# Retention scores of a hybrid block: three passes over high and low parts of q and k

## The chip, the cores and the metric

The kernel runs on one core of a Trainium2 chip. The metric is the device time of one launch in microseconds. Before the change it was 1746.51 us, the median of three runs that lie between 1746.11 and 1747.75 us.

## What is computed

The reference is a two-layer block over 528 tokens (16 meta tokens and 512 of the sequence) and 1024 channels. Layer 0 mixes a state-space group and a retention group, layer 1 a stick-breaking attention and a gated recurrence; a gated feed-forward part follows each. What the change touches is the retention group, four heads of 256 query, key and value channels:

```python
q = rotate_retnet(q.astype(f32).reshape(Bsz, T, RET_HEADS, RET_QK_DIM), pos)
k = rotate_retnet(k.astype(f32).reshape(Bsz, T, RET_HEADS, RET_QK_DIM), pos) * RET_QK_DIM ** -0.5
...
scores = jnp.einsum('bclhd,bcshd->bhcls', q, k) * decay[None, :, None]
inner = jnp.einsum('bhcls,bcshe->bclhe', scores, v)
```

The kernel doesn't cut the retention into chunks as the reference does. It computes the causal scores of all 528 tokens with all earlier ones and multiplies them by one decay table, which gives the same result.

## The kernel before

**Layout.** Activations lie with 128 channels on the partitions and the 528 tokens along the free dimension. Every large product is cut into *units*: one unit is the weights of 128 output channels against 1024 input channels, 8 blocks of 128 x 128. A unit runs on TensorE as three passes of one-pass float32 (f32r): weights high times activations high, weights high times activations low, weights low times activations high (`gemm`, the matmul at line 453). Each pass of a block covers 528 tokens in two pieces of 256 and 272 columns.

**How a unit's weights come.** SyncE loads them into one of two buffers `raw` as soon as the low part of the unit two before is done. ScalarE rounds them into `whi` (`split_hi`, line 843), VectorE takes the difference into `wlo` (`split_lo`, line 1315), and TensorE starts the unit when `lo_done` has counted it. `split_hi` waits until TensorE has finished with the `whi` buffer's last unit. VectorE takes each unit's result out of PSUM (`evacuate`, line 1347, called by `ret_tile`).

**The order around the change** is written out by hand, one program for each engine, in slots. The retention stage of head r has 8 units: two of q, two of k, two of v, two of the gate. `ret_stage(r)` on each engine runs over c = 0 to 7. In slot c TensorE multiplies unit c of head r and then does a step of the head before it (`ret_small(r - 1, c)`): at step 0 it transposes v, at step 2 it computes the scores, at step 4 the products with v, at step 5 the sums for the norm. In the same slot ScalarE runs `split_hi` for unit c + 1 (line 1032), and VectorE `split_lo` for unit c + 1 (line 1647), `ret_tile` for unit c - 1, and its share of the step: the centring and copy of v at step 1 (lines 1605 to 1618), the scores times the decay at step 3 (line 1624), the gated output at step 5, the norm at step 7. Each engine takes its instructions strictly in the order of its program; a wait holds back all that is behind it.

**Rotation.** `rotate` (lines 1590 to 1600) is six VectorE instructions over 528 columns; it writes `rq` or `rk`, float32 tensors of 128 x 2 x 528. For heads 1 to 3 it runs at the end of slot 4 (q) and of slot 6 (k) of the head's own stage. For head 0 it runs at the ends of slots 0 (q) and 1 (k) of stage 1, since the tables for it arrive only then. TensorE uses both at step 2, behind unit 2 of the following stage.

**Scores.** `causal` (line 485) computes the 1360 causal columns of a head in the six pieces of `RET_PIECES` (line 57): 288, 240, 400, 272, 144 and 16 query columns, each for one block of 128 keys (16 keys for the last piece) and for two halves of the 256 channels. The operands are float32, and the profile records each such product as two matmul instructions. The same routine serves the state-space group with `PIECES`.

**Behind the retention stages** the program goes on with the first half of layer 0's output projection. Its input, the eight tiles that are ready early, is split by `y_early` on ScalarE (line 1043) and on VectorE (lines 1683 to 1688), and TensorE takes up block k of its first unit when `ylo_done` has counted k + 1. The last head's steps 0 to 7 run behind the units of that projection.

Of the kernel before, what the change touches and what calls it, by code (L numbers as in the profile page):

```python
# [21 lines left out]
P = 128  # L22
# [147 lines left out]
def build(nc, x_h, vec_h, cst_h, dec_h, w_dt, w_ssd, w_ret, w_out0, w_fi0, w_fo0, w_l1, w_out1, w_fi1, w_fo1,  # L170
# [4 lines left out]
    with ctx:  # L175
# [30 lines left out]
        def scope():  # L206
            return ExitStack()

        with scope() as mix:
            yT = sb("yT", [P, 16, T], f32, mix)  # L210
            ub = sb("ub", [P, 2, 7 + T], f32, mix)


            qr, kr = sq, ub[:, :, 3:3 + T]
            vr = sb("vr", [P, 2, T], f32, mix)
            gr = sb("gr", [P, 2, T], f32, mix)
            with scope() as s1:
                xcv = sb("xcv", [P, 4, T], f32, s1)
                zc = sb("zc", [P, 2, T], f32, s1)
                xs = sb("xs", [P, 2, T], f32, s1)  # L220
                yb = sb("yb", [P, 2, T], f32, s1)
                dcol = sb("dcol", [P, 2 * SSD_GROUPS], f32, s1)
                x_dt = sb("x_dt", [P, NT, 256], f32, s1)
                cbs = sb("cbs", [P, CAUSAL], f32, s1)
                dec = [sb(f"dec{s}", [P, CAUSAL], f32, s1) for s in range(HPG)]
                cs_bc = sb("cs_bc", [P, HPG, T], f32, s1)
                dt_tok = sb("dt_tok", [P, NT, SSD_HEADS], f32, s1)
                ncs_tok = sb("ncs_tok", [P, NT, SSD_HEADS], f32, s1)
                dtx, dtl = (vr[0:SSD_HEADS, n, :] for n in range(2))
                csr, one_row = (gr[0:SSD_HEADS, n, :] for n in range(2))  # L230
                aexp = sb("aexp", [SSD_HEADS, 1], f32, s1)
            with scope() as s2:
                rq = sb("rq", [P, 2, T], f32, s2)
                rk = sb("rk", [P, 2, T], f32, s2)
                rt = sb("rt", [P, T], f32, s2)
                v_tok = sb("v_tok", [P, NT, 256], f32, s2)
                sdec = sb("sdec", [P, CAUSAL], f32, s2)
                osq = sb("osq", [P, 2, T], f32, s2)
                rope = sb("rope", [P, 2, T], f32, s2)
                rdec = sb("rdec", [P, RET_HEADS, T], f32, s2)  # L240
                stats = sb("stats", [P, NT, 6], f32, s2)
                mv = sb("mv", [P, NT, 2], f32, s2)
            with scope() as s3:
                qs = [sb(f"qs{s}", [P, T], f32, s3) for s in range(2)]
                ks = [sb(f"ks{s}", [P, T], f32, s3) for s in range(2)]
                q_turned, k_turned = (sb(n, [P, T], f32, s3) for n in ("q_turned", "k_turned"))
                vs, gt, xc, tr = vr[:, 0, :], vr[:, 1, :], gr[:, 0, :], gr[:, 1, :]
                ubx = ub[:, 0, 0:3 + T]
                gw = [sb(f"gw{s}", [P, 2 * P], f32, s3) for s in range(2)]
                sv_tok = [sb(f"sv_tok{s}", [P, NT, P], f32, s3) for s in range(2)]  # L250
                lbuf = sb("lbuf", [P, CAUSAL], f32, s3)
                spb = sb("spb", [P, CAUSAL], f32, s3)
                sp_hi = sb("sp_hi", [P, CAUSAL], f32r, s3)
                sp_lo = sb("sp_lo", [P, CAUSAL], f32r, s3)
                later = sb("later", [P, LATER], f32, s3)


                spare = slice(KD * P, KH * P)
                later_hi = (whi[0][:, spare], sb("later_hi", [P, 416], f32r, s3)[:], whi[1][:, spare])
                later_lo = (wlo[0][:, spare], sb("later_lo", [P, 416], f32r, s3)[:], wlo[1][:, spare])  # L260
                wts = [sb(f"wts{s}", [P, CAUSAL], f32, s3) for s in range(2)]
                lt, lb = (sb(n, [P, T], f32, s3) for n in ("lt", "lb"))
                ge, ti, la = ub[:, 1, 3:3 + T], sq[:, 0, :], sq[:, 1, :]
            with scope() as s4:
                y_hi = sb("y_hi", [P, KD, T], f32r, s4)
                y_lo = sb("y_lo", [P, KD, T], f32r, s4)
# [27 lines left out]
        def pcol(name, c=0, n=1, rows=P):  # L294
# [32 lines left out]

        tab_in, rot_done, tv_done, vtok_done, sc_done, sdec_done = (
            sem(n) for n in ("tab_in", "rot_done", "tv_done", "vtok_done", "sc_done", "sdec_done"))
        o_done, osq_done, osum_done, osums_done, oln_done, ors_done, yg_done, yret_done, gs_done = (  # L330
            sem(n) for n in ("o_done", "osq_done", "osum_done", "osums_done", "oln_done", "ors_done", "yg_done",
                             "yret_done", "gs_done"))
# [105 lines left out]
        def _(pe):  # L438
# [43 lines left out]
                                           src[:, c, P * i:P * i + SZ[i]], ident)  # L482
                ins.then_inc(done, 1)

            def causal(keys, queries, done, pieces):

                for j, q0, n, b, c0, _ in pieces:
                    for d, (kk, qq) in enumerate(zip(keys, queries)):
                        ins = pe.matmul(sp_[0:SZ[j], b, c0:c0 + n], kk[:, P * j:P * j + SZ[j]], qq[:, q0:q0 + n],  # L489
                                        start=d == 0, stop=d == len(keys) - 1)  # L490
                ins.then_inc(done, 1)

            def zeros_ahead(n):

# [24 lines left out]
            def ssd_small(g, step):  # L519

                if step == 0:
                    pe.wait_ge(silu_done, g + 1)
                    wait_count(pe, yln_done, g)
                    to_tokens(xs, 1, txs_done)
                if step == 1:
                    pe.wait_ge(xdt_done, g + 1)
                    causal([xcv[:, 2, :]], [xcv[:, 3, :]], cb_done, PIECES)
                if step in (3, 4):
                    ssd_values(g, step - 3)

# [47 lines left out]
            def ret_small(r, step):  # L578
                if step == 0:
                    wait_count(pe, yret_done, r)  # L580
                    pe.wait_ge(pair_free[(T_RET + 5) % 2], (T_RET + 5) // 2 + 1 + 4 * r)
                    to_tokens(vr, 0, tv_done)
                if step == 2:
                    pe.wait_ge(vtok_done, r + 1)
                    pe.wait_ge(rot_done, 2 * (r + 1))
                    causal([rk[:, 0, :], rk[:, 1, :]], [rq[:, 0, :], rq[:, 1, :]], sc_done, RET_PIECES)
                if step == 4:
                    pe.wait_ge(sdec_done, r + 1)
                    for c in range(2):
                        ret_values(c).then_inc(o_done, 1)  # L590
                if step == 5:
                    pe.wait_ge(yg_done, 2 * (r + 1))
                    pe.wait_ge(osum_done, r + 1)
                    for h in range(2):
                        ins = pe.matmul(sp_[:, h, 0:H2], ones, acc[:, h * H2:(h + 1) * H2], start=True, stop=True)
                    ins.then_inc(osums_done, 1)
# [240 lines left out]
        def _(act):  # L837
# [189 lines left out]
                    act.dma_start(rdec[:], dec_h).then_inc(tab_in, 16)  # L1027
            ret_gate(0, 0)

            def ret_stage(r):  # L1030
                for c in range(8):
                    split_hi(At(8, r, W_RET + c + 1))
                    if c == 0:
                        ret_gate(r - 1, 1)
                    if c == 7:
                        ret_gate(r, 0)
                    ret_small(r - 1, c)
# [271 lines left out]
        def _(ve):  # L1309
# [277 lines left out]
                    wait_count(ve, yg_done, 2 * r)  # L1587
                evacuate(At(8, r, W_RET + c), At(8, r, T_RET + c), (qr, kr, vr, gr)[c // 2][:, c % 2, :])

            def rotate(r, dst, src, last_tile, link):  # L1590
                t = At(8, r, T_RET + last_tile)
                ve.wait_ge(pair_free[t.par], t.half + 1)
                wait_count(ve, sc_done, r)
                cos, sin = rope[:, 0, :], rope[:, 1, :]
                ve.tensor_tensor(rt[:], src[:, 1, :], sin, ALU.mult)
                link(ve.tensor_tensor(dst[:, 0, :], src[:, 0, :], cos, ALU.mult))
                link(ve.tensor_tensor(dst[:, 0, :], dst[:, 0, :], rt[:], ALU.subtract))
                ve.tensor_tensor(rt[:], src[:, 1, :], cos, ALU.mult)
                link(ve.tensor_tensor(dst[:, 1, :], src[:, 0, :], sin, ALU.mult))
                ve.tensor_tensor(dst[:, 1, :], dst[:, 1, :], rt[:], ALU.add).then_inc(rot_done, 1)  # L1600

            def ret_small(r, step):
                if step == 1:
# [41 lines left out]
            def ret_stage(r):  # L1645
                for c in range(8):
                    split_lo(At(8, r, W_RET + c + 1))
                    if c == 0:
                        ret_tile(r - 1, 7)
                        if isinstance(r, int) and r == 1:  # L1650
                            rotate(0, rq, qr, 1, ch.link)
                    else:
                        ret_tile(r, c - 1)
                    ret_small(r - 1, c)
                    if c == 1 and isinstance(r, int) and r == 1:
                        ve.wait_ge(rot_done, 1)
                        rotate(0, rk, kr, 3, ch.link)
                    if c == 4:
                        rotate(r, rq, qr, 1, ch.link)
                    if c == 6:  # L1660
                        rotate(r, rk, kr, 3, ch.link)

            for c in range(8):
                ssd_slot(SSD_GROUPS - 1, c, At(8, 0, W_RET + c + 1),
# [431 lines left out]
```

## Time and profile before

| | before |
|---|---|
| median of 3 runs | 1746.51 us (1746.11 to 1747.75) |
| span of the profiled execution, first to last instruction | 1744.8 us |
| TensorE matmul busy | 1731.6 us (99%) |
| TensorE weight loads busy | 1653.1 us (95%) |
| VectorE busy | 1166.4 us (67%) |
| ScalarE busy | 756.2 us (43%) |
| mean granted TensorE clock over the span | 0.998 |

The profile gives one execution by its span; that execution has no separate time of its own, and the median of the runs is 1.7 us above the span. A row of the trace names a line of the kernel, the engine (PE is TensorE, PEld its weight loads, DVE VectorE, ACT ScalarE), the operation, what it wrote and read, and its shape. Matmuls overlap: the record of a matmul reaches past the start of the next one by some 0.16 us, so what a matmul costs the stream is read from the starts of successive ones, not from the durations. Windows and starts are in microseconds from the start of the span.

### The profile page before, as it was taken

The numbers are of one execution on the slowest core, as the hardware profiler recorded it, in microseconds if no ns is written. First come the engines' busy times: TensorE is split into PE (matmuls) and PEld (weight loads), VectorE is DVE, ScalarE is ACT, GpSimd is POOL, SyncE is SP. The second block draws the span as 40 slices with busy tenths as digits, with TensorE's granted clock in tenths as the row PEclk, the third lists the DMA queues.
The fourth block names the chain that finished last, engine by engine and source line by source line (L and its number), as shares of the span: only waits on it lengthen the run. The fifth ranks groups of instructions, "written<-read, shape, count | busy, mean of one in ns | idle before, by whom it ended". The sixth has DMA issues, their size and how long they took to land.

```text
span 1744.8 us, 34207 instructions
## 1 busy us (share of the span) xinstructions
PE 1731.6 (99%) x13476; PEld 1653.1 (95%) x13476; DVE 1166.4 (67%) x1697; ACT 756.2 (43%) x1052; POOL 7.6 (0%) x35
## 2 busy tenths in 40 slices
PE   9999999999999999999999999999999999999998
PEld 7999999999999999999999999999989999999887
DVE  7888766556466878874334777777775688888333
ACT  5455432224334323232223877777874433233222
POOL 0000000000000000000000000000000000000000
PEclk9999999999999999999999999999999999999999
DMA  4322232222223232323223222222212322223222
GB/s 160 124 86 85 97 110 70 76 73 72 62 86 96 84 96 84 94 95 100 83 86 104 66 76 77 76 76 78 84 62 85 97 85 95 96 84 110 100 84 80
DMA packets 43887, 154.20 MB, mean 88 GB/s; under 512 B 5136, under 2 KB 8208, under 8 KB 43168
## 3 DMA queue, kind: packets, MB, share of 16 engines
q1 hardware_dynamic: 42064, 146.10, 26.7%
q10 hardware_dynamic: 1744, 6.99, 1.1%
q8 instruction: 56, 0.92, 0.2%
q14 instruction: 23, 0.19, 0.0%
HBM read 146.62 MB, written 2.13 MB: 85 GB/s over the span
## 4 chain that ended last, share of the span: by engine, by line
PE 94%; DVE 3%; ACT 2%; issue 1%; DMA 0%; DVEq 0%; SPq 0%; ACTq 0%
PE gp L453 81%; PE small L489 2%; PE small L654 2%; PE small L573 1%; PE small L541 1%; PE small L705 1%; PE gp L813 1%; PE small L716 1%; PE small L676 1%; PE small L481 1%; DVE wlo L1315 0%; PE small L672 0%; DVE spb L1804 0%; PE small L684 0%; ACT lbuf L1145 0%
## 5 line engine op out<-in xcount | busy, mean ns | idle before, releaser
L453 PE MATMUL gp<-hn_hi,whi 128*128 128x256 f32 (+2 forms) x3200 | 658.9, 287 | 0.4 <-DVE wlo L1315 0.2
L453 PE MATMUL gp<-hn_hi,wlo 128*128 128x256 f32 (+2 forms) x3200 | 648.0, 284 | 0.0
L453 PE MATMUL gp<-hn_lo,whi 128*128 128x256 f32 (+2 forms) x3200 | 646.7, 283 | 0.0
L843 ACT ACTIVATE whi<-raw 128x1024 fp32r<-128x1024 f32 (+1 forms) x248 | 272.9, 1101 | 720.0 <-PE gp L453 719.5
L1315 DVE TENSOR_TENSOR wlo<-raw,whi 128x1024 fp32r<-128x1024 f32 (+1 forms) x248 | 316.3, 1275 | 329.2 <-ACT whi L843 329.0
L453 PEld LDWEIGHTS gp<-hn_hi,whi 128*128 128x128 f32 x3200 | 500.6, 189 | 3.9 <-DVE wlo L1315 1.0
L453 PEld LDWEIGHTS gp<-hn_lo,whi 128*128 128x128 f32 x3200 | 498.2, 188 | 0.0
L453 PEld LDWEIGHTS gp<-hn_hi,wlo 128*128 128x128 f32 x3200 | 497.5, 188 | 0.0
L453 PE MATMUL gp<-hid_hi,wlo 128*128 128x256 f32 (+1 forms) x506 | 132.5, 318 | 0.0
L453 PE MATMUL gp<-hid_hi,whi 128*128 128x256 f32 (+1 forms) x506 | 132.4, 318 | 0.0
L453 PE MATMUL gp<-hid_lo,whi 128*128 128x256 f32 (+1 forms) x506 | 132.1, 317 | 0.0
L453 PEld LDWEIGHTS gp<-hid_lo,whi 128*128 128x128 f32 x506 | 84.2, 188 | 6.8
L453 PEld LDWEIGHTS gp<-hid_hi,wlo 128*128 128x128 f32 x506 | 84.1, 188 | 6.6
L453 PEld LDWEIGHTS gp<-hid_hi,whi 128*128 128x128 f32 x506 | 84.1, 189 | 6.4
L1357 DVE SCALAR_TENSOR_TENSOR cu<-ubf,vec,cu 128x528 f32<-128x528 f32 (+1 forms) x88 | 67.1, 762 | 11.6 <-DVE cu L1355 3.1
L1357 DVE SCALAR_TENSOR_TENSOR cg<-ubf,vec,cg 128x528 f32<-128x528 f32 (+1 forms) x88 | 67.0, 762 | 11.4
L1347 DVE TENSOR_TENSOR ubf<-gp,rstd 128x528 f32<-128x528 f32 (+1 forms) x88 | 61.8, 702 | 13.8 <-DVE wlo L1315 8.7
L853 ACT ACTIVATE sq<-hT 128x528 f32<-128x528 f32 (+1 forms) x39 | 25.0, 645 | 83.3 <-DVE hT L1698 81.6
L453 PE MATMUL gp<-y_hi,whi 128*128 128x256 f32 (+2 forms) x256 | 51.9, 284 | 0.0
L453 PE MATMUL gp<-y_lo,whi 128*128 128x256 f32 (+2 forms) x256 | 51.9, 284 | 0.0
L453 PE MATMUL gp<-y_hi,wlo 128*128 128x256 f32 (+2 forms) x256 | 51.7, 283 | 0.0
L1698 DVE TENSOR_TENSOR hT<-gp,hT 128x528 f32<-128x528 f32 (+5 forms) x47 | 32.9, 701 | 17.5 <-PE gp L453 12.5
(261 smaller groups left out, 1777.3 us busy)
## 6 DMA issues: line engine op xcount, KB each, us to landing
raw<-in SPq DMA_DIRECT2D x217, 512.0 KB, 3.5
raw<-in SPq DMA_DIRECT2D x32, 704.0 KB, 4.0
cs_bc<-cs_scratch ACTq DMA_DIRECT2D x4, 1056.0 KB, 5.6
q_turned<-qs SPq DMA_DIRECT2D x16, 132.0 KB, 4.3
k_turned<-ks SPq DMA_DIRECT2D x16, 132.0 KB, 4.1
hT<-in SPq DMA_DIRECT2D x3, 528.0 KB, 7.1
out<-yT SPq DMA_DIRECT2D x6, 256.0 KB, 2.4
rdec<-in ACTq DMA_DIRECT2D x1, 1056.0 KB, 7.7
```

Source lines behind the costliest of these rows:

```text
L453: ins = pe.matmul(psum[:, h, c0:c0 + n_cols], wp[w.par][:, cols], rp[:, k0 + k, q0:q0 + n_cols], start=first and k == 0 and n == 0, stop=l ...
L481: ins = pe.transpose(sp_[0:SZ[i], bank0 + i // 2, (i % 2) * 256 + c * P:(i % 2) * 256 + (c + 1) * P], src[:, c, P * i:P * i + SZ[i]], ident)
L489: ins = pe.matmul(sp_[0:SZ[j], b, c0:c0 + n], kk[:, P * j:P * j + SZ[j]], qq[:, q0:q0 + n], start=d == 0, stop=d == len(keys) - 1)
L541: ins = pe.matmul(sp_[rows, b, skip:n], x_dt[0:SZ[j], j, P * c + HEAD * e:P * c + HEAD * (e + 1)], dec[2 * c + e][0:SZ[j], OFF[j] + at - P ...
L573: ins = pe.matmul(sp_[:, b, skip:n], v_tok[0:SZ[j], j, c * P:(c + 1) * P], sdec[0:SZ[j], OFF[j] + at - P * j:OFF[j] + q0 + n - P * j], sta ...
L654: pe.matmul(sp_[:, bk, c0:c0 + w], kk[at:at + HEAD, k0:k0 + P], qq[at:at + HEAD, q0:q0 + w], start=c0 == 0, stop=True, skip_group_check=True)
L843: act.activation(whi[w.par][:, 0:kt * P], raw[w.par][:, 0:kt * P], ACT.Copy).then_inc(hi_done, 1)
L853: act.activation(sq[:, s, :], hT[:, m, :], ACT.Square).then_inc(sq_done, 1)
L1315: ve.tensor_tensor(wlo[w.par][:, n], raw[w.par][:, n], whi[w.par][:, n].bitcast(f32), ALU.subtract).then_inc(lo_done, 1)
L1347: ins = ve.tensor_tensor(dst, gout(t.par, t0), rstd[:, t0:T], ALU.mult)
L1357: ins = ve.scalar_tensor_tensor(dst, src[:, t0 + k:k + T], w0(k), dst, ALU.mult, ALU.add)
L1698: ve.tensor_tensor(hT[:, m, t0:T], gout(t.par, t0), hT[:, m, t0:T], ALU.add)\
```

## The change

The rotation now writes one float32 buffer, `rot`, for q and k in turn. ScalarE copies it, rounded to f32r, into `rq_hi` or `rk_hi` (`rotated_hi`, a copy of 128 x 1056), and VectorE subtracts that from `rot` into `rq_lo` or `rk_lo` (`rotated_lo`, 128 x 1056). TensorE computes each piece and half of the scores as three f32r matmuls (high by high, high by low, low by high) into the same PSUM columns: 36 matmuls a head in place of 12 float32 products. The product of the two low parts is left out. The wait for the rotations at step 2 becomes a wait for both low parts. The widths of the pieces don't change.

```diff
-                rq = sb("rq", [P, 2, T], f32, s2)
-                rk = sb("rk", [P, 2, T], f32, s2)
+                rq_hi = sb("rq_hi", [P, 2, T], f32r, s2)
+                rk_hi = sb("rk_hi", [P, 2, T], f32r, s2)
...
+                rot = sb("rot", [P, 2, T], f32, s2)
+                rq_lo = sb("rq_lo", [P, 2, T], f32r, s2)
+                rk_lo = sb("rk_lo", [P, 2, T], f32r, s2)
...
+            def ret_scores(r):
+
+                pe.wait_ge(rlo_done, 2 * (r + 1))
+                for j, q0, n, b, c0, _ in RET_PIECES:
+                    for d in range(2):
+                        for p, (kk, qq) in enumerate(((rk_hi, rq_hi), (rk_hi, rq_lo), (rk_lo, rq_hi))):
+                            ins = pe.matmul(sp_[0:SZ[j], b, c0:c0 + n], kk[:, d, P * j:P * j + SZ[j]],
+                                            qq[:, d, q0:q0 + n], start=d == 0 and p == 0, stop=d == 1 and p == 2)
+                ins.then_inc(sc_done, 1)
...
                     pe.wait_ge(vtok_done, r + 1)
-                    pe.wait_ge(rot_done, 2 * (r + 1))
-                    causal([rk[:, 0, :], rk[:, 1, :]], [rq[:, 0, :], rq[:, 1, :]], sc_done, RET_PIECES)
+                    ret_scores(r)
...
+            def rotated_hi(dst, count):
+
+                act.wait_ge(rot_done, count)
+                act.activation(dst[:], rot[:], ACT.Copy).then_inc(rhi_done, 1)
+
             def ret_stage(r):
                 for c in range(8):
                     split_hi(At(8, r, W_RET + c + 1))
                     if c == 0:
                         ret_gate(r - 1, 1)
+                    if isinstance(r, int) and r == 1 and c in (0, 1):
+                        rotated_hi((rq_hi, rk_hi)[c], c + 1)
+                    if c in (5, 7):
+                        rotated_hi(rq_hi if c == 5 else rk_hi, 2 * r + (1 if c == 5 else 2))
                     if c == 7:
                         ret_gate(r, 0)
                     ret_small(r - 1, c)
...
+            def rotated_lo(dst, hi, count):
+
+                ve.wait_ge(rhi_done, count)
+                ve.tensor_tensor(dst[:], rot[:], hi[:].bitcast(f32), ALU.subtract).then_inc(rlo_done, 1)
+                ve.wait_ge(rlo_done, count)
...
                     if c == 0:
                         ret_tile(r - 1, 7)
                         if isinstance(r, int) and r == 1:
-                            rotate(0, rq, qr, 1, ch.link)
+                            rotate(0, qr, 1, ch.link)
                     else:
                         ret_tile(r, c - 1)
+                    if isinstance(r, int) and r == 1 and c in (1, 2):
+                        rotated_lo((rq_lo, rk_lo)[c - 1], (rq_hi, rk_hi)[c - 1], c)
+                    if c == 5:
+                        rotated_lo(rq_lo, rq_hi, 2 * r + 1)
+                    if c == 7:
+                        rotated_lo(rk_lo, rk_hi, 2 * r + 2)
                     ret_small(r - 1, c)
                     if c == 1 and isinstance(r, int) and r == 1:
-                        ve.wait_ge(rot_done, 1)
-                        rotate(0, rk, kr, 3, ch.link)
+                        rotate(0, kr, 3, ch.link)
                     if c == 4:
-                        rotate(r, rq, qr, 1, ch.link)
+                        rotate(r, qr, 1, ch.link)
                     if c == 6:
-                        rotate(r, rk, kr, 3, ch.link)
+                        rotate(r, kr, 3, ch.link)
```

`causal` keeps its one other use, the state-space scores, with the same instructions as before.

## Rows read from the trace of the kernel before

**Rows 1.** The page: TensorE's busy time, and the chain that ended last, by line.

```profile
PE 1731.6 (99%) x13476; PEld 1653.1 (95%) x13476; DVE 1166.4 (67%) x1697; ACT 756.2 (43%) x1052; POOL 7.6 (0%) x35
PE gp L453 81%; PE small L489 2%; PE small L654 2%; PE small L573 1%; PE small L541 1%; PE small L705 1%; PE gp L813 1%; PE small L716 1%; PE small L676 1%; PE small L481 1%; DVE wlo L1315 0%; PE small L672 0%; DVE spb L1804 0%; PE small L684 0%; ACT lbuf L1145 0%
```

**Rows 2.** TensorE's waits, whole span: line, releaser: us in total, times, longest.

```profile
PE small L453 <- DVE wlo L1375: 2.1, 1, 2.1
...
PE gp L453 <- DVE wlo L1315: 0.2, 1, 0.2
```

**Rows 3.** Timeline of TensorE around head 0's scores: start, length in us, line, count.

```profile
262.05 0.41 PE L453 MATMUL gp<-hn_hi,wlo 128*128 128x256 f32 x2
...
264.99 0.41 PE L453 MATMUL gp<-hn_hi,wlo 128*128 128x256 f32 x2
265.23 4.89 PE L489 MATMUL small<-rq,rk 128*128 128x288 f32 x24
270.05 0.51 PE L453 MATMUL gp<-hn_hi,whi 128*128 128x256 f32 x2
```

**Rows 4.** Matmuls by shape: count, busy us, mean ns; L453 is f32r, L489 float32.

```profile
L453 PE MATMUL gp<-hn_lo,whi 128*128 128x256 f32 x1600 | 449.6, 281 | 0.0
...
L453 PE MATMUL gp<-hid_hi,whi 128*128 128x512 f32 x154 | 60.6, 393 | 0.0
...
L489 PE MATMUL small<-rq,rk 128*128 128x400 f32 x16 | 6.0, 499 | 0.0
...
L489 PE MATMUL small<-rq,rk 128*128 128x240 f32 x16 | 3.9, 366 | 0.0
...
L489 PE MATMUL small<-rq,rk 128*128 128x144 f32 x16 | 2.6, 286 | 0.0
```

**Rows 5.** Weight loads of line 489: ns least/median/most, starts, shapes (rows*columns of weights).

```profile
L489 PEld LDWEIGHTS small<-rq,rk x96: 92/190/191, 265.1 to 448.0; 128*128 128x128 f32 x80, 128*16 128x16 f32 x16
```

**Rows 6.** Timeline of VectorE in slots 0 to 2 of stage 1.

```profile
253.35 0.71 DVE L1600 TENSOR_TENSOR rq<-rq,rt 128x528 f32<-128x528 f32 x1
253.97 1.22 DVE L1315 TENSOR_TENSOR wlo<-raw,whi 128x1024 fp32r<-128x1024 f32 x1
...
255.85 1.73 DVE L1609 BATCH_NORM_STATS2 stats<-small 128x6 f32<-128x256 f32 x5
...
260.17 0.69 DVE L1595 TENSOR_TENSOR rt<-ub,rope 128x528 f32<-128x528 f32 x1
...
264.24 1.22 DVE L1315 TENSOR_TENSOR wlo<-raw,whi 128x1024 fp32r<-128x1024 f32 x1
265.50 0.71 DVE L1347 TENSOR_TENSOR sq<-gp,rstd 128x528 f32<-128x528 f32 x1
```

**Rows 7.** Timeline of ScalarE in the same slots; in brackets its idle time before.

```profile
252.66 1.06 ACT L843 ACTIVATE whi<-raw 128x1024 fp32r<-128x1024 f32 x1 [1.95 <-PE gp L453]
259.63 1.06 ACT L843 ACTIVATE whi<-raw 128x1024 fp32r<-128x1024 f32 x1 [5.91 <-PE gp L453]
```

**Rows 8.** The same two operations, rounding and difference, at 528 columns.

```profile
L1050 ACT ACTIVATE hn_hi<-yT 128x528 fp32r<-128x528 f32 x8 | 4.4, 628 | 0.0
...
L1680 DVE TENSOR_TENSOR hn_lo<-yT,hn_hi 128x528 fp32r<-128x528 f32 x8 | 5.1, 702 | 0.1
```

**Rows 9.** The page, DMA issues: the weight loads, count, size, us to landing.

```profile
raw<-in SPq DMA_DIRECT2D x217, 512.0 KB, 3.5
```

**Rows 10.** Stretches: line 497 at the start (matmuls of 448 columns), TensorE at the end.

```profile
1.23:4.93 3.70, 3.70 (x10) 1.48 (x11) 1.00 0.78 259
4.93:6.83 1.90, 1.90 (x11) 0.89 (x9) 1.00 0.92 337
...
1736.30:1738.90 2.60, 1.08 (x9) 1.00 0.01 3
1738.90:1744.80 5.90, 0.38 (x3) 0.50 0.52 178
```

**Rows 11.** End of stage 3: VectorE's early low parts, TensorE behind the projection's first unit.

```profile
423.46 4.42 DVE L1680 TENSOR_TENSOR hn_lo<-yT,hn_hi 128x528 fp32r<-128x528 f32 x7
...
430.52 1.25 PE L481 MATMUL small<-cst,vr 128*128 128x128 f32 x10
```

More of the change, by code:

```diff
@@ L329, in build @@
             sem(n) for n in ("tab_in", "rot_done", "tv_done", "vtok_done", "sc_done", "sdec_done"))
+        rhi_done, rlo_done = sem("rhi_done"), sem("rlo_done")
         o_done, osq_done, osum_done, osums_done, oln_done, ors_done, yg_done, yret_done, gs_done = (
@@ L483, in to_tokens, with causal @@
                 ins.then_inc(done, 1)
[L485 to L490, printed above, removed]
-                ins.then_inc(done, 1)
+            def causal(keys, queries, done):
+                for j, q0, n, b, c0, _ in PIECES:
+                    ins = pe.matmul(sp_[0:SZ[j], b, c0:c0 + n], keys[:, P * j:P * j + SZ[j]], queries[:, q0:q0 + n],
+                                    start=True, stop=True)
+                ins.then_inc(done, 1)
+            def ret_scores(r):
[6 more added lines that the diff above has]
+                ins.then_inc(sc_done, 1)
             def zeros_ahead(n):
@@ L526, in ssd_small @@
                     pe.wait_ge(xdt_done, g + 1)
-                    causal([xcv[:, 2, :]], [xcv[:, 3, :]], cb_done, PIECES)
+                    causal(xcv[:, 2, :], xcv[:, 3, :], cb_done)
                 if step in (3, 4):
@@ L1588, in ret_tile, with rotate @@
                 evacuate(At(8, r, W_RET + c), At(8, r, T_RET + c), (qr, kr, vr, gr)[c // 2][:, c % 2, :])
-            def rotate(r, dst, src, last_tile, link):
+            def rotated_lo(dst, hi, count):
+                ve.wait_ge(rhi_done, count)
+                ve.tensor_tensor(dst[:], rot[:], hi[:].bitcast(f32), ALU.subtract).then_inc(rlo_done, 1)
+                ve.wait_ge(rlo_done, count)
+            def rotate(r, src, last_tile, link):
                 t = At(8, r, T_RET + last_tile)
@@ L1595, in rotate @@
                 ve.tensor_tensor(rt[:], src[:, 1, :], sin, ALU.mult)
-                link(ve.tensor_tensor(dst[:, 0, :], src[:, 0, :], cos, ALU.mult))
-                link(ve.tensor_tensor(dst[:, 0, :], dst[:, 0, :], rt[:], ALU.subtract))
+                link(ve.tensor_tensor(rot[:, 0, :], src[:, 0, :], cos, ALU.mult))
+                link(ve.tensor_tensor(rot[:, 0, :], rot[:, 0, :], rt[:], ALU.subtract))
                 ve.tensor_tensor(rt[:], src[:, 1, :], cos, ALU.mult)
-                link(ve.tensor_tensor(dst[:, 1, :], src[:, 0, :], sin, ALU.mult))
-                ve.tensor_tensor(dst[:, 1, :], dst[:, 1, :], rt[:], ALU.add).then_inc(rot_done, 1)
+                link(ve.tensor_tensor(rot[:, 1, :], src[:, 0, :], sin, ALU.mult))
+                ve.tensor_tensor(rot[:, 1, :], rot[:, 1, :], rt[:], ALU.add).then_inc(rot_done, 1)
             def ret_small(r, step):
```

## The prediction

> **What bounds the kernel.** I read the page first: TensorE is busy for 1731.6 of 1744.8 us, and on the chain that ended last the weight products of line 453 alone are 81% [rows 1]. Next its waits: the list of them has nine rows, the first of 2.1 us and the last of 0.2 us [rows 2], some 7 us in all, and none is at the retention scores. So whatever TensorE no longer has to do is won, and any new wait of TensorE is paid in full; VectorE and ScalarE matter only where they make it wait. The third view is the timeline around the scores [rows 3], the fourth those of VectorE and ScalarE in the first three slots of stage 1 [rows 6, 7], since the change puts two hand-overs between these engines there.
>
> **The products.** One head's scores run from 265.23 to 270.05, 4.82 us [rows 3], for 1360 columns in two halves. A float32 column costs (499 - 366) / 160 = 0.83 ns in each of two records [rows 4], 1.66 ns. An f32r column costs (393 - 281) / 256 = 0.44 ns [rows 4], and the stream needs 2.94 us for 12 pairs of 256 and 272 columns [rows 3], 0.245 us a pair, so an f32r matmul takes 7 ns + 0.4375 ns a column. For the wide pieces: 288 columns 133 ns, 400 182 ns, 272 126 ns.
>
> The narrow pieces (240, 144 and 16 columns) are not shown: the narrowest f32r row has 256 columns. From below, the same line: 112, 70 and 14 ns. From above, the whole float32 price, 2 x 0.83 ns a column: about 404, 244 and 50 ns. Between them lies the weight load, which every matmul has: 190 ns for 128 weight columns, 92 ns for 16 [rows 5], so (190 - 92) / 112 x 128 = 112 ns of loading for a full block. I take 118 ns for 240 (nearest is the 256-column row, 119 ns by the line above), 112 ns for 144 (the load ends last) and 30 ns for 16. One pass is then 133 + 118 + 182 + 126 + 112 + 30 = 701 ns, and three passes over two halves 4.2 us: 0.6 us a head less than before, **2.5 us** for four heads. The ends: with the line, 637 ns a pass and 3.8 us a head, 4.0 us won in all; with the float32 price, 1139 ns a pass and 6.8 us a head, 8.1 us lost.
>
> By the Trainium skill (TensorE: Matmul & The Clock Gate, Back-to-back issue gap) a warm matmul of N columns takes N / 2.4 + 2.5 ns, which would make the pair 225 ns; the trace has 245, and the measurement decides. By the page's figure a head would take 3.5 us and all four would win 5.3 us.
>
> **The extra elementwise work.** The rounding of 1056 columns on ScalarE: 1.06 us for 1024 columns [rows 7] and 0.63 for 528 [rows 8], so 1.09. The difference on VectorE: 1.22 [rows 6] and 0.70 [rows 8], so 1.26. Eight of each, 8.7 and 10.1 us. For heads 1 to 3 the two run in slots 5 and 7, more than a slot ahead of the scores that use them; a slot lasts a unit, about 5.9 us on TensorE (48 matmuls at 0.1225), and the split, the tile and these fit, so I cost them at nothing there, but for the end of stage 3. Were that cover gone, each would cost its 1.1 or 1.3 us.
>
> **Head 0 is another case.** Its rotations lie in slots 0 and 1 of stage 1, and its scores follow unit 2 of the same stage. Before, VectorE ends the rotation of k with the start of the next split at 264.24 plus a tail, 264.33, and TensorE takes it at 265.23 [rows 3, 6]: 0.9 us of slack. I walk the new order along VectorE and ScalarE, hand-overs at some 0.03 us.
> - The rotation of q ends at 254.06 [rows 6]. ScalarE's program now has its rounding in slot 0, ahead of the split of slot 1. That split ran at 252.66, while VectorE was still rotating [rows 7]; now it starts when the rounding has ended: 254.06 + 1.09 + 1.06, so VectorE's own part starts at 256.3 in place of 253.97. **2.3 us.**
> - In slot 1 the low part of q comes between the tile and the work on v. **1.3 us.** What lies between the split's start and the rotation's end stays at 264.33 - 253.97 = 10.36 us [rows 6], so the rotation of k ends at 256.3 + 10.36 + 1.26 = 267.9.
> - Then ScalarE rounds k (to 269.05) and only then comes to the split of slot 2 (to 270.15), which ran at 259.63 before [rows 7]; VectorE does its part (1.26, to 271.4), the tile of slot 2 (0.65) and at last the low part of k (1.26): 273.4. **9.0 us** behind the rotation's end.
>
> The scores start at 273.4 in place of 265.23: TensorE idles **8.2 us**, once. Behind `rlo_done` on its queue stand the scores and unit 3; the weights of unit 3 are ready at 271.4, so nothing else is late. SyncE's loads follow each low part of a weight unit and so shift by as much; a load lands 3.5 us after its issue [rows 9], less than the 5.9 us of a unit, so I cost the shift at nothing; were a load late, it would cost up to its 3.5 us.
>
> **The clock behind that hole.** At the span's end TensorE was busy 1.08 of 2.60 us and its granted clock then stood at 0.50, which is 1.2 GHz [rows 10]. An idle 8.2 us will do the same. How it comes back is seen at the start: ten matmuls of 448 columns take 3.70 us, the next ten 1.90 [rows 10] (the clock's column has no record that early and reads 1.00; the pace tells it). So 3.7 us of half pace, **1.9 us** lost. From below nothing, if the clock held; from above twice that.
>
> **The end of stage 3.** In slot 7 the low part of k (1.26 us) now stands before the norm of head 2 and the first of VectorE's early low parts, which started at 423.46, so was ready at 424.2 [rows 11]. TensorE's first unit of the projection ended at 430.52 [rows 11] and so began 5.9 us before, at 424.6: 0.4 us of slack, **0.8 us** of wait. Behind it VectorE makes a tile in 0.63 us (4.42 / 7), TensorE uses one in 0.73, so it doesn't grow. At the ends of stages 1 and 2 unit 0 of the next stage has its weights already, and the shift is hidden.
>
> **Sum.** + 8.2 + 1.9 + 0.8 - 2.5 = + 8.4 us on a span of 1744.8, 1753.2; with the 1.7 us by which the median of the runs exceeds that span, 1754.9.
>
> **Rivals.**
> - *Narrow pieces at the float32 price.* 240, 144 and 16 columns at four times the f32r rate: + 8.1 in place of - 2.5, so + 19.0: **1765.5**. For it: no f32r row below 256 columns exists to deny it. Against it: the weight load alone explains a floor near 112 ns, and the rate falls evenly from 512 to 256 columns [rows 4].
> - *The low parts find cover* (not slower). If the scores of head 0 started at 265.2 because the two roundings didn't hold up the splits behind them, there would be no hole and no loss of clock: 0.8 - 2.5, at the column line 0.8 - 4.0, so **1743.3 to 1744.8**. It decides if VectorE's low part of k is ready by 265.2, 8.2 us sooner than the walk gives. For it: VectorE is idle for a third of the span [rows 1]. Against it: program order alone makes the chain of rotation, rounding, split, split, tile and difference, and before there were 0.9 us to spare.
> - *f32r operands taken as float32.* Three products at 4.82 / 2 per half and head add 9.6 us a head, about 50 us in all. The f32r products of line 453 take one record each and 0.44 ns a column [rows 4]; nearly excluded.
>
> **Chances.** The forecast 0.66, with the hole certain by the code's order and only its size open: the hole 7.5 to 9, the clock 0 to 3.7, the products - 4.0 to 0, so 1751 to 1759. Narrow pieces dear, wholly or in part: 0.24, 1757 to 1767. Low parts covered 0.05, the rest 0.05. The range is 1751.3 to 1766. About 0.2% (3.5 us) is what a measurement can tell from no change here: faster by more 0.04, within it 0.07, slower by more 0.89.
>
> **What would show it.** Right: on TensorE's waits a new row of about 8 us, once, at the scores' line with the low part of k as releaser; a granted clock of 0.5 in the stretch from some us into the hole to some us behind it; scores of heads 1 to 3 at about 4.2 us each; a wait of under 1 us at the projection's first unit; matmuls of 144 columns near 112 ns apart. The products' step is wrong if heads 1 to 3 take over 4.8 us, the walk if the hole is below 6 or above 10 us, and the whole forecast if no hole is there.

## The result, and the profile after

The changed kernel takes 1754.65 us (median of 4 runs, 1754.33 to 1755.14), the kernel before, run beside it, 1747.13 us (4 runs, 1746.11 to 1747.88); the medians differ by 7.5 us. The ratio of the runs is 1.0046, 95% interval 1.0034 to 1.0058. The profiled execution has a span of 1753.4 us, 8.6 us above the one before, and took 1755.14 us itself.

TensorE's busy time on the page of the changed kernel is the same as before to the tenth [rows 1], though the span has grown:

```profile
PE 1731.6 (99%) x13524; PEld 1657.2 (95%) x13524; DVE 1176.3 (67%) x1705; ACT 764.8 (44%) x1060; POOL 7.6 (0%) x35
```

What grew is the idle time. (In the busy time two things nearly cancel, both measured below: shorter products, and a slower clock behind the hole.) TensorE's waits after the change (line, releaser: us in total, times, longest) begin with a row that was not there [rows 2], and have a second new one, the last shown:

```profile
PE small L502 <- DVE rk_lo L1614: 7.8, 1, 7.8
PE small L457 <- DVE wlo L1396: 2.3, 1, 2.3
...
PE gp L457 <- DVE hn_lo L1712: 0.6, 1, 0.6
```

Line 502 is the new matmul of the scores, line 1614 the new difference on VectorE, 457 the matmul of the units (453 before), 1712 the early low parts (1680 before). One wait of 7.8 us, once: that is head 0 alone.

ScalarE in slots 0 to 2 of stage 1, after; line 1045 is the new rounding, line 855 the split (843 before, [rows 7]); in brackets the idle time ahead and what ended it:

```profile
254.50 1.09 ACT L1045 ACTIVATE rq_hi<-rot 128x1056 fp32r<-128x1056 f32 x1 [3.37 <-DVE rot L1627]
255.49 1.04 ACT L855 ACTIVATE whi<-raw 128x1024 fp32r<-128x1024 f32 x1
268.31 1.08 ACT L1045 ACTIVATE rk_hi<-rot 128x1056 fp32r<-128x1056 f32 x1 [11.78 <-DVE rot L1627]
269.30 2.13 ACT L855 ACTIVATE whi<-raw 128x1024 fp32r<-128x1024 f32 x2
```

Each rounding waits for VectorE's rotation, and each split stands behind a rounding in ScalarE's queue. The second rounding waits 11.78 us, and the last row joins two splits that had both fallen behind it. VectorE in the same stretch, to be held beside [rows 6]; lines 1336 and 1368 are the low part of a weight unit and the tile:

```profile
253.75 0.71 DVE L1627 TENSOR_TENSOR rot<-rot,rt 128x528 f32<-128x528 f32 x1
256.56 1.23 DVE L1336 TENSOR_TENSOR wlo<-raw,whi 128x1024 fp32r<-128x1024 f32 x1 [2.10 <-ACT whi L855]
...
258.45 1.25 DVE L1614 TENSOR_TENSOR rq_lo<-rot,rq_hi 128x1056 fp32r<-128x1056 f32 x1
...
267.51 0.71 DVE L1627 TENSOR_TENSOR rot<-rot,rt 128x528 f32<-128x528 f32 x1
270.37 1.23 DVE L1336 TENSOR_TENSOR wlo<-raw,whi 128x1024 fp32r<-128x1024 f32 x1 [2.15 <-ACT whi L855]
271.63 0.71 DVE L1368 TENSOR_TENSOR sq<-gp,rstd 128x528 f32<-128x528 f32 x1
272.25 1.25 DVE L1614 TENSOR_TENSOR rk_lo<-rot,rk_hi 128x1056 fp32r<-128x1056 f32 x1
```

VectorE now stops twice, 2.10 and 2.15 us, and each time for a split that ScalarE had not begun. TensorE beside it: the scores start at 273.65, and the unit behind them at 280.08 [rows 3].

```profile
265.40 0.41 PE L457 MATMUL gp<-hn_hi,wlo 128*128 128x256 f32 x2
273.65 0.58 PE L502 MATMUL small<-rq_hi,rk_hi 128*128 128x288 f32 x1 [7.84 <-DVE rk_lo L1614]
...
280.08 0.49 PE L457 MATMUL gp<-hn_hi,whi 128*128 128x256 f32 x2
```

That is 6.43 us of scores. For head 1 they take 4.10 (334.55 to 338.65 below). Stretches of the changed kernel around the hole; behind the length of each stretch stand the busy times (counts in brackets) of PE, PEld, DVE, ACT and POOL, and the third figure from the right is the granted clock:

```profile
265.80:268.40 2.60, 0.01 (x1) 0.00 (x0) 2.35 (x4) 0.09 (x1) 0.00 (x0) 0.99 0.00 0
268.40:273.60 5.20, 0.00 (x0) 0.00 (x0) 3.16 (x4) 2.99 (x3) 0.00 (x0) 0.50 0.16 31
273.60:278.60 5.00, 4.95 (x19) 4.96 (x20) 1.87 (x2) 0.00 (x0) 0.00 (x0) 0.50 0.55 181
278.60:280.10 1.50, 1.50 (x20) 1.50 (x18) 0.00 (x0) 0.00 (x0) 0.00 (x0) 1.00 0.03 11
```

The clock went to 0.50 (1.2 GHz) inside the hole and stayed there for the first 5 us of the scores: 19 of the 36 matmuls start in 5.0 us, the other 17, most of them narrower, in the 1.5 us behind (the row counts 20, with two that reach in from before and the first of the next unit).

Head 1's scores, at full clock, from TensorE's timeline (start, length; six matmuls of each width, of which the first of each stands here, and the first two of 144 columns):

```profile
334.55 0.29 PE L502 MATMUL small<-rq_hi,rk_hi 128*128 128x288 f32 x1
...
335.35 0.28 PE L502 MATMUL small<-rq_hi,rk_hi 128*128 128x240 f32 x1
...
336.02 0.34 PE L502 MATMUL small<-rq_hi,rk_hi 128*128 128x400 f32 x1
...
337.11 0.28 PE L502 MATMUL small<-rq_hi,rk_hi 128*128 128x272 f32 x1
...
337.87 0.23 PE L502 MATMUL small<-rq_hi,rk_hi 128*128 128x144 f32 x1
337.93 0.28 PE L502 MATMUL small<-rq_lo,rk_hi 128*128 128x144 f32 x1
...
338.49 0.17 PE L502 MATMUL small<-rq_hi,rk_hi 128*16 128x16 f32 x1
...
338.65 0.49 PE L457 MATMUL gp<-hn_hi,whi 128*128 128x256 f32 x2
```

From one start to the next: 0.80, 0.67, 1.09, 0.76, 0.62 and 0.16 us for six, so 133, 112, 182, 127, 103 and 27 ns each.

At the end of stage 3 [rows 11] TensorE waits for the first early low part: pairs of matmuls follow each other by 0.245 us, here by 1.01, which leaves 0.77 us.

```profile
432.77 0.41 PE L457 MATMUL gp<-hn_hi,wlo 128*128 128x256 f32 x2
433.78 0.48 PE L457 MATMUL gp<-hn_hi,whi 128*128 128x256 f32 x2 [0.61 <-DVE hn_lo L1712]
```

### The profile page after: what moved, and what is told of

Same layout as the page of the kernel before. It is cut to its first block, busy times and chain, and to the rows that moved or that the text cites. A ratio compares the mean times of both kernels' runs of the same rounds, so it can differ in the third digit from the quotient of the medians.

```text
span 1753.4 us, 34327 instructions
## 1 busy us (share of the span) xinstructions
PE 1731.6 (99%) x13524; PEld 1657.2 (95%) x13524; DVE 1176.3 (67%) x1705; ACT 764.8 (44%) x1060; POOL 7.6 (0%) x35
## 4 chain that ended last, share of the span: by engine, by line
PE 93%; DVE 4%; ACT 2%; issue 1%; DMA 0%; DVEq 0%; SPq 0%; ACTq 0%
PE gp L457 80%; PE small L666 2%; PE small L586 1%; PE small L554 1%; PE small L717 1%; PE small L502 1%; PE gp L825 1%; PE small L728 1%; DVE wlo L1336 1%; PE small L492 1%; PE small L688 1%; ACT whi L855 0%; PE small L485 0%; PE small L684 0%; DVE spb L1836 0%
```

## The experiments

All start from the changed kernel. The medians of the kernel before, run beside them, lie between 1746.2 and 1746.6, and a ratio is uncertain by 0.1 to 0.2%, 1.6 to 3.5 us; where less is at stake the traces decide, not the medians.

**The hole filled with zeros.** Is it the clock that makes head 0's scores slow?

```diff
+                if isinstance(r, int) and r == 0:
+                    for _ in range(38):
+                        pe.matmul(sp_[:, 3, 0:448], never2[:, 0:P], never2[:], start=True, stop=True)
                 pe.wait_ge(rlo_done, 2 * (r + 1))
```

> 38 matmuls of zeros (448 columns, 0.187 us each, 7.1 us) run in TensorE's hole before head 0's scores, in place of idling. Theory of the prediction (the scores of head 0 took 6.4 us in place of 4.1 because the clock fell to half while TensorE idled): the granted clock stays at 1.0 throughout, the scores of head 0 take 4.1 us like those of the other heads, and they start no earlier than before, near 273.6; the median falls by 2.3 us to about 1752.3. Rival (head 0's scores are slow because their operands have only just been written, or because they are the first of their kind): they take 6.4 us as before and the median stays at 1754.6.

Measured: 1752.14 us (6 runs), a ratio to before of 1.0032 (1.0019 to 1.0044). Its timeline, and two of its stretches:

```profile
265.44 7.36 PE L500 MATMUL small<-never 128*128 128x448 bf16 x38
273.36 0.40 PE L505 MATMUL small<-rq_hi,rk_hi 128*128 128x288 f32 x1 [0.55 <-DVE rk_lo L1617]
...
277.56 0.49 PE L457 MATMUL gp<-hn_hi,whi 128*128 128x256 f32 x2
```

```profile
265.20:273.30 8.10, 7.60 (x42) 3.82 (x40) 5.84 (x7) 3.08 (x3) 0.00 (x0) 1.00 0.07 20
273.30:277.60 4.30, 4.24 (x37) 4.25 (x37) 1.94 (x3) 0.00 (x0) 0.00 (x0) 1.00 0.59 183
```

The clock stays at 1.0, the scores start at 273.36, about where they did, and the next unit at 277.56: 4.2 us in place of 6.4, and 4.1 for the other heads. The rival falls: to 0.1 us it was the clock that made them slow. The hole itself is there as before, only busy.

**Float32 products, all else as changed.** What are the passes worth by themselves?

```diff
-                        for p, (kk, qq) in enumerate(((rk_hi, rq_hi), (rk_hi, rq_lo), (rk_lo, rq_hi))):
...
+                        ins = pe.matmul(sp_[0:SZ[j], b, c0:c0 + n], rk_hi[:, d, P * j:P * j + SZ[j]].bitcast(f32),
+                                        rq_hi[:, d, q0:q0 + n].bitcast(f32), start=d == 0, stop=d == 1)
```

> All of the change's rounding, differences, waits and order stays; the scores alone go back to 12 float32 products a head, taken of the two high parts (the products with the low parts are left out). Theory (the passes are worth 0.72 us a head, 2.9 us in all, and the loss lies in the order of the queues): the scores of heads 1 to 3 take 4.82 us in place of 4.10, the hole stays near 7.8 us, and the median rises by 2.9 us to about 1757.5. Rival (the narrow pieces eat up what the passes give, the loss lies in the products): the median stays at 1754.6 or falls.

Measured: 1757.51 us (4 runs), ratio 1.0059 (1.0042 to 1.0076). Head 1's scores in its timeline run from 335.73 to 340.54, 4.81 us, and the wait in front of head 0's is 7.9 us:

```profile
335.73 4.89 PE L501 MATMUL small<-rq_hi,rk_hi 128*128 128x288 f32 x24
340.54 0.51 PE L457 MATMUL gp<-hn_hi,whi 128*128 128x256 f32 x2
```

So at full clock the passes win 0.7 us a head, 2.9 us in four, and the loss lies elsewhere. The medians differ by 2.86 us; against the intervals that alone would not show it, the timeline does. (Some of that difference is the clock's: head 0's scores, still behind the hole, take 7.62 us here, 273.55 to 281.17, in place of 6.43.)

**The roundings moved, one and then both.** Is the hole made by the order of ScalarE's queue?

```diff
-                    if isinstance(r, int) and r == 1 and c in (0, 1):
-                        rotated_hi((rq_hi, rk_hi)[c], c + 1)
+                    if isinstance(r, int) and r == 1 and c == 1:
+                        rotated_hi(rq_hi, 1)
+                        rotated_hi(rk_hi, 2)
```

> ScalarE's rounding of head 0's q moves behind the split of slot 1; that of k stays ahead of the split of slot 2. Theory (each rounding holds up the split behind it): the split of slot 1 starts at 253.1 again, VectorE is 2.1 us earlier from there on, the hole falls from 8.0 to 5.9 us, the clock still drops, and the median falls by 2.1 us to about 1752.5. Rival (the hole is set by the work that VectorE was given, not by the order on ScalarE): the hole stays near 8 us and the median near 1754.6.

```diff
-                    if isinstance(r, int) and r == 1 and c in (0, 1):
-                        rotated_hi((rq_hi, rk_hi)[c], c + 1)
+                    if isinstance(r, int) and r == 1 and c in (1, 2):
+                        rotated_hi((rq_hi, rk_hi)[c - 1], c)
```

> Both roundings of head 0 move behind the split of the slot after. Theory (each rounding holds up the split behind it): 2.1 us for q and 2.2 us for k (its rounding runs beside VectorE's split), so the hole falls from 8.0 to 3.6 us, and the median by 4.3 us to about 1750.3 if the clock still drops in the shorter hole, and to about 1748 if it holds. Rival (the hole is set by the work that VectorE was given): the hole stays near 8 us and the median near 1754.6.

Measured: 1751.51 us (8 runs), ratio 1.0029 (1.0019 to 1.0040), for q alone; 1749.59 us (10 runs), ratio 1.0013 (1.0004 to 1.0023), for both. The first row of TensorE's waits, for q alone:

```profile
PE small L502 <- DVE rk_lo L1615: 5.6, 1, 5.6
```

And for both, the wait and the stretches around the scores:

```profile
PE small L502 <- DVE rk_lo L1614: 3.4, 1, 3.4
```

```profile
265.60:268.80 3.20, 0.00 (x0) 0.00 (x1) 3.13 (x5) 2.03 (x2) 0.00 (x0) 1.00 0.25 60
268.80:269.50 0.70, 0.67 (x5) 0.70 (x6) 0.70 (x1) 0.00 (x0) 0.00 (x0) 0.97 0.77 316
269.50:272.90 3.40, 3.40 (x15) 3.38 (x14) 1.15 (x2) 0.00 (x0) 0.00 (x0) 0.50 0.47 154
```

The wait goes from 7.8 to 5.6 to 3.4 us, 2.2 at each step, with the same work on every engine; the rival, that the added work sets the hole, accounts for no more than what is left. What is left is VectorE's own: in the hole it is busy nearly throughout (3.13 of 3.20 us). The difference of q, and behind the rotation of k the low part of the weights, the tile and the difference of k, come to 1.3 + 1.3 + 0.6 + 1.3 us by the rows above; less the 0.9 us of slack before [rows 3, 6] that is 3.6, and TensorE's hole is 3.6 (265.01 + 0.25 to 268.83).

And in the traced execution even the shorter hole costs clock: it still reads 1.00 when the scores begin, and falls to 0.50 some 0.6 us into them. The ten executions are not alike: four took 1750.4 to 1750.5 us at a mean clock of 0.996 over the span, two 1747.3 and 1747.5 us at 0.999, and the traced one, 1749.59 us at 0.997, lies between. So what the clock costs behind this hole seems to change from one execution to the next, and in those two it may have cost nothing; only one of the ten was traced. The steps of 2.2 us are read from the traces for that reason, and not from the medians.

**The passes in another order.** The 144-column matmuls start 111 ns apart where their columns need 70. Can the weight load hide under a wide matmul?

```diff
-                for j, q0, n, b, c0, _ in RET_PIECES:
+                for together in ((0,), (1,), (3,), (2, 4), (5,)):
                     for d in range(2):
                         for p, (kk, qq) in enumerate(((rk_hi, rq_hi), (rk_hi, rq_lo), (rk_lo, rq_hi))):
+                            for piece in together:
+                                j, q0, n, b, c0, _ = RET_PIECES[piece]
...
```

> The three passes of the 144-column piece alternate with those of the 400-column piece in place of following each other; nothing else moves. If the weight load of 112 ns is what spaces the 144-column matmuls, and it can run ahead under a wide one, a pair takes about 182 + 65 ns in place of 182 + 112: six times 45 ns, 0.27 us a head, and the scores of heads 1 to 3 take 3.83 us in place of 4.10; the median falls by 1.0 us to about 1753.6. If a load can't run ahead by more than one matmul (the load for the wide one then fills the narrow one's time), or if narrow f32r columns are dear by themselves, the scores stay at 4.10 us and the median at 1754.6.

Measured: 1754.71 us (4 runs), ratio 1.0048 (1.0032 to 1.0063): nothing won. In its timeline (a row joins one matmul of 400 and one of 144 columns) the six pairs take 1.71 us, from 338.34 to 340.05, just what the six of 400 and the six of 144 take after the change alone (1.09 + 0.62).

```profile
338.34 0.41 PE L504 MATMUL small<-rq_hi,rk_hi 128*128 128x400 f32 x2
338.59 0.46 PE L504 MATMUL small<-rq_lo,rk_hi 128*128 128x400 f32 x2
...
340.05 0.17 PE L504 MATMUL small<-rq_hi,rk_hi 128*16 128x16 f32 x1
```

A shorter stretch of the same trace parts a pair, and shows the weight loads (PEld; its row joins the load of a 400-column matmul and that of the 144-column one behind it):

```profile
338.82 0.23 PE L504 MATMUL small<-rq_lo,rk_hi 128*128 128x144 f32 x1
338.82 0.30 PEld L504 LDWEIGHTS small<-rq_hi,rk_lo 128*128 128x128 f32 x2
338.88 0.39 PE L504 MATMUL small<-rq_hi,rk_lo 128*128 128x400 f32 x1
```

The load for the next 400-column matmul starts only when the 144-column one does, at 338.82. So the narrow matmul's own load is hidden under the wide one, but the wide one's has just the narrow one's 65 ns to hide under. From a wide matmul's start to the narrow one's it now is 0.23 us (338.59 to 338.82) where 0.18 would do. That is the expectation's second case: a load runs no more than one matmul ahead, and one load sticks out beside each narrow matmul in either order.

The time alone doesn't tell this from narrow columns that are dear by themselves. The next run does.

**Half the keys in the 144-column piece.**

```diff
-                            ins = pe.matmul(sp_[0:SZ[j], b, c0:c0 + n], kk[:, d, P * j:P * j + SZ[j]],
+                            m = HEAD if j == 3 else SZ[j]
+                            ins = pe.matmul(sp_[0:m, b, c0:c0 + n], kk[:, d, P * j:P * j + m],
```

> The changed kernel, but the piece of 144 columns takes 64 of its 128 keys (the scores of the other 64 keys of that block are left out): the matmuls stream the same 144 columns against 64 weight columns. If the weight load spaces them (112 ns for 128 columns), the load is now 56 ns and the line of 7 ns + 0.4375 ns a column counts, 70 ns: six times 42 ns less, the scores of heads 1 to 3 take 3.85 us in place of 4.10, and the median falls by about 1.0 us to 1753.6. If narrow f32r columns are dear by themselves, the matmuls stay 112 ns apart, the scores at 4.10 us and the median at 1754.6.

Measured: 1753.50 us (4 runs), ratio 1.0037 (1.0017 to 1.0057). The 144-column matmuls of head 1, with 64 weight columns:

```profile
336.95 0.23 PE L503 MATMUL small<-rq_hi,rk_hi 128*64 128x144 f32 x1
337.01 0.23 PE L503 MATMUL small<-rq_lo,rk_hi 128*64 128x144 f32 x1
...
337.35 0.17 PE L503 MATMUL small<-rq_hi,rk_hi 128*16 128x16 f32 x1
```

Their loads beside those of full blocks (count, busy us, mean ns):

```profile
L503 PEld LDWEIGHTS small<-rq_lo,rk_hi 128*128 128x128 f32 x8 | 1.5, 189 | 0.0
...
L503 PEld LDWEIGHTS small<-rq_lo,rk_hi 128*64 128x64 f32 x2 | 0.3, 135 | 0.0
```

Six matmuls take 0.40 us, 67 ns each, in place of 103 on the mean. The same columns at the wide pieces' rate: narrow f32r matmuls are not dear, their weight load is. (The edit halves the rows of the result too, which no run separates; that the load counts, and not those rows, rests on the starts of the loads in the experiment before.) The Trainium skill (TensorE: Matmul & The Clock Gate, LDWEIGHTS) gives P / 1.2 ns for the load of P weight columns, by an estimate from that 107 ns for 128 of them and 53 for 64. The 111 ns between the 144-column matmuls agree with the first, and the two kinds of load differ by 54 ns (189 - 135); the spacing at 64 columns can't show the second, since 67 ns are already what the columns need.

**The order put right.** If the loss is the order's alone, it can be had back and the passes kept. Beside the moved roundings, head 0's scores run behind unit 3, and VectorE rotates k ahead of the work on v; the low part of k of the other heads leaves slot 7 for slot 1 of the next stage.

On TensorE, in stage 1:

```diff
+                first = isinstance(r, int) and r == 1
...
-                    ret_small(r - 1, c)
+                    if first and c in (2, 3):
+                        if c == 3:
+                            ret_small(0, 2)
+                    else:
+                        ret_small(r - 1, c)
```

On VectorE, the added lines (`rotate` was there; `first` as above):

```diff
+                    if first and c == 1:
+                        rotated_lo(rq_lo, rq_hi, 1)
                         rotate(0, kr, 3, ch.link)
+                    elif first and c in (2, 4):
+                        ret_small(0, c - 1)
+                        if c == 2:
+                            rotated_lo(rk_lo, rk_hi, 2)
+                    else:
+                        if c == 1:
+                            rotated_lo(rk_lo, rk_hi, 2 * r)
...
```

> Both roundings behind the splits as in the experiment before; in stage 1 the scores of head 0 run behind unit 3 in place of unit 2, the rotation of k comes ahead of the work on v, and the decay step of head 0 one slot later; the low part of k of heads 1 to 3 is made in slot 1 of the next stage in place of slot 7. Theory (the loss is one hole of 8.0 us, the clock's 2.3 us behind it and 0.6 us at the projection's first unit, all of the order's making): none of the three is left, no wait of TensorE at the scores or the projection's first unit, clock at 1.0, four times 4.1 us of scores, and the median is 1754.65 - 10.9 = 1743.7, 3.4 us below the kernel before the change. Rival (the added work of VectorE and ScalarE costs time wherever it stands): part of the hole comes back at another wait and the median stays at or above 1747.

Measured: 1742.71 us (11 runs, 1742.19 to 1743.87) beside 1746.34 before (21 runs): ratio 0.9979 (0.9970 to 0.9988). It is faster than both kernels, 3.6 us below the one before. The passes account for 2.9 us of that; the rest is within the interval of 1.6 us to either side, and TensorE's wait near the start of the span (line 457, `wlo`), which the change doesn't touch, alone varied from 1.0 to 2.7 us among the traces. Its waits of TensorE begin so, with no row of the scores or of the projection's first unit in the list:

```profile
PE small L457 <- DVE wlo L1401: 1.7, 1, 1.7
PE small L510 <- DVE never L1389: 1.2, 1, 1.2
PE small L808 <- ACT sq L1323: 1.0, 1, 1.0
```

Around head 0's scores, which take 4.10 us here (271.15 to 275.25), TensorE is busy throughout and at full clock:

```profile
245.00:310.00 65.00, 65.00 (x517) 63.91 (x516) 48.42 (x88) 23.86 (x29) 0.00 (x0) 1.00 0.25 76
```

**Both together.** The same order with the alternating passes:

> The order of the experiment before, and the 144-column passes alternating with the 400-column ones. If the alternating passes save 0.27 us a head: 1742.7. If they save nothing: 1743.7, as without them.

Measured: 1742.89 us (11 runs), ratio 0.9981 (0.9972 to 0.9990): no gain over the order alone, as the timeline of the alternating passes had already shown.

## Why the prediction was right

The forecast came true by its own mechanism: no step of it failed, and the sizes compare so:

| step | predicted | in the trace |
|---|---|---|
| hole before head 0's scores | 8.2 us | 8.0 (265.4 + 0.25 to 273.65) |
| clock behind it | 1.9 us | 2.3 (6.43 - 4.10) |
| first unit of the projection | 0.8 us | 0.8 (1.01 - 0.245) |
| products, four heads | - 2.5 us | - 2.9 (4 x (4.82 - 4.10)) |
| sum | + 8.4 us | + 8.2 of the span's + 8.6 |

The sum is nearer than its terms. The hole was put 0.2 us too long, the clock 0.4 us too cheap and the gain of the products 0.4 us too small, and 0.4 us of the span's growth lie in no term; that the median came out within 0.3 us of the forecast is in part luck. The mechanism is not: each term was found where it had been put.

- **The walk through the queues** holds step by step. VectorE's idle times of 2.10 and 2.15 us ahead of the two splits are the hand-overs it foretold, the rounding takes 1.09 us, the difference 1.25. Moving the roundings took out 2.2 us each. What slack there had been, 0.9 us [rows 3, 6], was the figure to start from.
- **The clock** cost a little more than at the start of the span, and between 1.6 and 2.8 us in the traces with a hole (5.74 us of scores with q moved, 5.75 with both and 6.43 as changed, against 4.10; 7.62 against 4.81 with float32 products); filled with zeros, the hole cost none.
- **The products** won 0.1 us a head more than forecast. For 144 columns the weight load was the bound, as taken: 111 ns from one to the next, 103 on the mean of six, since the second follows the first after 0.06 us (the first one's load began at 337.75, under the wide matmul before it). A matmul of 16 columns took 27 ns where 30 was taken. One of 240 took 112 where 118 was taken; the line of 7 ns + 0.4375 ns a column and the load give the same there, so it doesn't tell them apart. The upper end of that sum was too high: 2 x 0.83 ns a column make 398, 239 and 27 ns of the narrow pieces, not 404, 244 and 50, so 7.2 us lost and not 8.1, and 1764.6 for the rival of dear narrow pieces.
- **The rival of dear narrow pieces** falls with the six matmuls at 67 ns, and that of f32r operands taken as float32 with the 4.10 us of a head. **The rival of covered low parts** was wrong for this change, but its time, 1743.3 to 1744.8, is about what the kernel gives once its condition is made true: 1742.7, with the wait at the projection's first unit gone as well.
- **The extra work on ScalarE and VectorE** costs nothing where it has cover: in the version with the order put right all of it is still there.

Of the span's growth 0.4 us lies ahead of the first place where the change can delay anything: the last instruction of q's rotation starts at 253.75 in place of 253.35 [rows 6]. Half of that is TensorE's first wait, 2.3 us in place of 2.1 [rows 2]; the rest was not followed.

## What to carry to other kernels

In a kernel whose one engine is busy 99% of the time, a helper instruction costs what stands behind it in its queue, not its own length: two roundings of 1.1 us placed ahead of the splits cost 4.4 us of an 8 us hole, and moved behind them, nothing that the trace shows. Walk each new wait along the queues for every place where the code runs, the first pass of a loop above all: three of four heads had more than a slot to spare, the first had 0.9 us. And price a matmul with few columns by the larger of its stream and the weight load that has to fit beside it, and a hole in TensorE's work by its length and then some for the clock behind it.

## What the runs showed of the hardware that was not expected

- The clock can fall after the hole has ended: with both roundings moved, in the execution that was traced, it was still 1.00 when TensorE took up the scores and 0.50 from 0.6 us later, and they took 1.7 us longer than at full clock (5.75 against 4.10). A wait of 3.4 us was not safe there, though two of the ten executions, by their times and mean clocks, may have got through without the loss; the hole filled with matmuls of zeros cost no clock.
- A weight load of 112 ns did not run ahead by more than one matmul: with 400 and 144 columns in turn, the load for the wide matmul started with the narrow one before it, and had 65 ns to hide under. So the pairs take 0.29 us, as when each width runs by itself, though the two streams need only 182 + 67 = 249 ns.
